# Moving PSUM evictions from ScalarE to VectorE in a mixture-of-experts decoder trunk

### What does this kernel compute?

```python
def swiglu(h, w1, w3, w2):
    return (jax.nn.silu(h @ w1) * (h @ w3)) @ w2

def moe_ffn(h, router_w, w1, w3, w2):
    ...
    logits = (t @ router_w).astype(f32)
    top_v, top_i = lax.top_k(logits, TOP_K)
    probs = jax.nn.softmax(top_v, axis=-1)
    gates = jnp.sum(jax.nn.one_hot(top_i, N_EXPERTS, dtype=f32) * probs[..., None], axis=1)
    out = jnp.zeros((B * L, D), f32)
    for e in range(N_EXPERTS):
        y = swiglu(t, w1[e], w3[e], w2[e]).astype(f32)
        out = out + gates[:, e:e + 1] * y
    return out.astype(h.dtype).reshape(B, L, D)
```

### What was edited?

`y_out` moves from ScalarE to VectorE, where it stands between the gate and `make_pick` in an expert's first step; its last call moves too. `slot_tokens` moves from the end of an expert's second step to its first, between the two `lo` of the `w2` units. The `hi` and `lo` of unit `EX_BASE + 2` move from the end of the last norm to later: `hi` to just before the first gather, `lo` to just after the first `slot_tokens`. Loops are rolled to match.

```diff
@@ scalar
             norm(3, lambda c: 16 + 8 * FF_STEPS + c + 1)
-            hi(EX_BASE + 2)
...
-            def y_out(it, i, ahead=4):
-
-                act.wait_ge(used, i * RAW + (FF_USED + ahead))
-                act.wait_ge(y_free, START + it)
-                for half in range(2):
-                    act.activation(y_f[:, 512 * half:512 * half + 512], ps[:, 3 + half, :],
-                                   ACT.Copy).then_inc(y_ready, 1)
-
...
-            def step(i, it=None):
-
-
-                unit(4, i)
-                if it is not None:
-                    y_out(it, i)
-                for j in range(1, 4):
+            def step(i):
+
+
+                for j in range(4):
                     unit(4 + j, i)
...
             def expert(b, e):
                 i = b * BLOCK_STEPS + e * EX_STEPS
-                step(i, b * EXPERTS + e)
-                with act.Fori(2, EX_STEPS) as s:
+                with act.Fori(1, EX_STEPS) as s:
                     step(i + (s - 1))
                 gather_high(b * EXPERTS + e + 1)
...
                 if isinstance(b, int):
+                    hi(EX_BASE + 2)
                     gather_high(0)
...
-            y_out(nb * EXPERTS, nb * BLOCK_STEPS, 0)
@@ vector
             norm(3, V_N2 + 8, split_it=False)
-            lo(EX_BASE + 2)
...
             make_pick(0, 0)
             slot_tokens(0, first=True)
+            lo(EX_BASE + 2)
...
+            def y_out(it, i, ahead=4):
+
+                dve.wait_ge(used, i * RAW + (FF_USED + ahead))
+                dve.wait_ge(y_free, START + it)
+                for half in range(2):
+                    dve.tensor_copy(y_f[:, 512 * half:512 * half + 512], ps[:, 3 + half, :]
+                                    ).then_inc(y_ready, 1)
+
...
                 gate(i, w3_used)
                 if it is not None:
+                    y_out(it, i)
                     make_pick(it + 1, e + 1)
                 for j in range(1, 4):
                     lo(EX_BASE + 4 + j, i)
                 turned_low(i)
                 lo(EX_BASE + 8, i)
+                if it is not None:
+                    slot_tokens(it + 1)
                 lo(EX_BASE + 9, i)
...
                 step(i, w3_used, it, e)
-                step(i + 1, (i + 1) * RAW + (FF_USED + 2))
-                slot_tokens(it + 1)
-                with dve.Fori(3, EX_STEPS) as s:
+                with dve.Fori(2, EX_STEPS) as s:
                     step(i + (s - 1), (i + (s - 1)) * RAW + (FF_USED + 2))
                 gather_low(it + 1)
...
+            y_out(nb * EXPERTS, nb * BLOCK_STEPS, 0)
             dve.wait_ge(margin_exp, 1)
```

### Where does the old version spend its time?

The page is one execution under the profiler, slowest core; times in us unless marked ns, Lnnn a source line. Parts: engine busy times, 40 slices in busy tenths (PEclk is TensorE's granted clock), DMA queues, the critical chain, the costliest instruction groups (busy, mean ns, idle before and its releaser), DMA issues.

```text
span 1613.4 us, 23226 instructions
## 1 busy us (share of the span) xinstructions
PE 1524.4 (94%) x8402; PEld 1315.6 (82%) x8402; DVE 1248.2 (77%) x1210; ACT 965.7 (60%) x821; POOL 54.4 (3%) x63
## 2 busy tenths in 40 slices
PE   6999899998999799999999999999999999999992
PEld 5999899998999778878878878878887887887881
DVE  4886766666777568888878888888887887887884
ACT  4455443335355357767767767776766776776771
POOL 3000100000000100000000000000000000000000
PEclk9998999999998799999999999999999999999996
DMA  9541665454442469999999999999999999999972
GB/s 298 170 140 43 215 209 181 157 191 136 142 131 68 176 230 378 356 333 377 362 342 355 374 341 358 372 350 345 377 353 312 384 359 344 367 357 342 380 266 95
DMA packets 215263, 446.32 MB, mean 277 GB/s; under 512 B 7464, under 2 KB 63200, under 8 KB 214952
## 3 DMA queue, kind: packets, MB, share of 16 engines
q1 hardware_dynamic: 208176, 421.59, 73.5%
q0 software_dynamic: 5904, 21.74, 3.6%
q10 hardware_dynamic: 1136, 2.36, 0.4%
HBM read 433.98 MB, written 11.75 MB: 276 GB/s over the span
## 4 chain that ended last, share of the span: by engine, by line
PE 91%; DVE 5%; ACT 2%; issue 1%; DMA 1%; ACTq 0%; SPq 0%; DVEq 0%; POOLq 0%
PE ps L1361 27%; PE ps L1362 27%; PE ps L1363 27%; DVE w_lo L805 2%; PE ps L1411 2%; PE ps L1674 2%; PE ps L1491 1%; ACT w_hi L507 1%; PE ps L1377 1%; PE ps L1511 1%; PE ps L1605 1%; PE ps L1647 1%; DVE x_tok L1342 0%; PE ps L1500 0%; DVE rstd L823 0%
## 5 line engine op out<-in xcount | busy, mean ns | idle before, releaser
L805 DVE TENSOR_TENSOR w_lo<-raw,w_hi 128x2048 fp32r<-128x2048 f32 x401 | 910.8, 2290 | 204.5 <-ACT w_hi L507 197.2
L507 ACT ACTIVATE w_hi<-raw 128x2048 fp32r<-128x2048 f32 x401 | 761.3, 1917 | 222.4 <-PE ps L1363 221.6
L1361 PE MATMUL ps<-w_hi,xg 128*128 128x512 f32 x896 | 365.6, 408 | 22.6 <-DVE w_lo L805 20.6
L1363 PE MATMUL ps<-w_hi,xg 128*128 128x512 f32 x896 | 359.6, 401 | 0.0
L1362 PE MATMUL ps<-w_lo,xg 128*128 128x512 f32 x896 | 359.4, 401 | 0.0
L1361 PE MATMUL ps<-h_hi,w_hi 128*128 128x264 f32 x736 | 216.4, 294 | 17.2 <-DVE h_lo L832 15.1
L1361 PEld LDWEIGHTS ps<-w_hi,xg 128*128 128x128 f32 x896 | 172.0, 192 | 66.4 <-DVE w_lo L805 24.2
L1363 PE MATMUL ps<-h_hi,w_lo 128*128 128x264 f32 x736 | 212.0, 288 | 0.0
L1362 PE MATMUL ps<-h_lo,w_hi 128*128 128x264 f32 x736 | 211.9, 288 | 0.0
L1363 PEld LDWEIGHTS ps<-w_hi,xg 128*128 128x128 f32 x896 | 171.5, 191 | 41.8
L1362 PEld LDWEIGHTS ps<-w_lo,xg 128*128 128x128 f32 x896 | 171.9, 192 | 38.0
(11 more groups left out here) (267 smaller groups left out, 1375.4 us busy)
## 6 DMA issues: line engine op xcount, KB each, us to landing
raw<-in_moe_w_dram SPq DMA_DIRECT2D x336, 1024.0 KB, 6.8
raw<-in_ffn_w_dram SPq DMA_DIRECT2D x33, 1024.0 KB, 5.4
raw<-in_w_in_dram SPq DMA_DIRECT2D x24, 1024.0 KB, 5.8
raw<-in_w_out_dram SPq DMA_DIRECT2D x8, 1024.0 KB, 5.2
hstate<-in_state_hgrn_dram POOLq DMA_DIRECT2D x2, 2048.0 KB, 12.1
out_dram<-hstate POOLq DMA_DIRECT2D x2, 2048.0 KB, 9.3
y_pair<-y_rows POOLq DMA_DIRECT2D x2, 1024.0 KB, 6.3
x_rows<-in_x_prompt_dram SPq DMA_DIRECT2D x1, 1024.0 KB
```

The costliest lines, as they stand in the source:

```text
L507: act.activation(w_hi[:, s, :], raw[:, r, :], ACT.Copy).then_inc(hi_made, 1)
L805: dve.tensor_tensor(w_lo[:, s, :], raw[:, r, :], w_hi[:, s, :].bitcast(F32), ALU.subtract).then_inc(split, 1)
L1361: pe.matmul(out, l_hi, r_hi, start=start, stop=False)
L1363: return pe.matmul(out, l_lo, r_hi, start=False, stop=stop)
```

### How long did it take before?

| | before |
|---|---|
| median of three runs | 1,611.98 us |
| profiled execution, its own time | 1,615.13 us |
| its span | 1,613.4 us |
| PE busy | 1,524.4 us (94%) |
| DVE busy | 1,248.2 us (77%) |
| ACT busy | 965.7 us (60%) |
| chain that ended last | PE 91%, DVE 5%, ACT 2% |
| `w_lo` on DVE, mean of 401 | 2.290 us |
| `w_hi` on ACT, mean of 401 | 1.917 us |

### What was predicted before the run?

TensorE was taken to set the pace in the expert stage, standing still only where an expert begins. 1612.0 + 3.2 (start of the experts) - 1.0 (eight experts) + 0.2 (last eviction) = 1614.4 us, range 1606 to 1623.

### Did it help?

The kernel now needs 1.6% more time.

| | before | after |
|---|---|---|
| median | 1,611.64 us (4 runs) | 1,638.41 us (4 runs, 1,635.68 to 1,640.79) |
| ratio to before | | 1.0162, 95% interval 1.0138 to 1.0185 |
| span of the profiled execution | 1,613.4 us | 1,634.9 us |
| PE busy | 1,524.4 us | 1,522.7 us |
| DVE busy | 1,248.2 us | 1,256.8 us |

A forecast was written before the change was run, and what follows sets the result against it.

The forecast's parts named there:

- the slot instructions must await TensorE's slot matmuls and cost roughly 0.3 us: Between the last two `w_lo` of an expert's first step, the moved slot instructions wait for TensorE's matmuls, costing roughly 0.3 us.
- Only 0.4 us is won per expert: Where an expert begins, `w_lo` of the step's second unit is ready at about 707.6 instead of 708.0.
- a wait of about 2.1 us still drops the clock: At each expert's start TensorE's wait, 2.58 us before, shortens to about 2.1 us and still drops its clock.
- The predicted loss of 3.2 us at the start of the experts: The late unit's subtraction ends at 565.9, moving the low gather from 564.19 to about 567.4: 3.2 us lost.
- The way to slower: Slot instructions hold TensorE at each first step's last unit, dropping the clock: 1.5 us eight times, 1626 us; slower 0.30.

### Why was the prediction wrong?

The prediction gave 1,614.4 us, no change, with 1,606 to 1,623 us as its range; the kernel took 1,638.41 us instead of 1,611.64, 1.62% slower.

**The main cause.** The slot instructions, moved between the last two `w_lo` subtractions of an expert's first step, wait there for the scatter of `y_f` to land, and the change made that scatter late. With the evictions on VectorE, GpSimd issues the scatter 0.4 us after a run of three 2.3 us subtractions has begun; it then spans 7.2 us instead of 1.0 and lands 14.5 us after its issue instead of 5.6. TensorE stops for the `w_lo` that stands behind the wait, 1.6 to 3.2 us at each of eight experts, 22.3 us together. Two runs show it. Issuing the scatter 0.6 us earlier, by putting the evictions ahead of the gate, gave 1,612.64 us. Leaving its issue inside the first subtraction, but putting 1.1 us of one-operand work behind that subtraction, cut the span to 2.75 us and gave 1,612.48 us. From the changed kernel to the one with the evictions first, the span fell by 24.1 us: TensorE's stops for `w_lo` by 39.1 - 18.3 = 20.8 us, and its busy time in the expert stage by 988.92 - 985.59 = 3.3 us. Those 3.3 us are two stretches at half clock more, one in an expert and one behind the last expert. Against the traced execution of the kernel before, the stops for `w_lo` grew by 39.1 - 20.6 = 18.5 us, and the start of the experts lost 3.6 us.

**The step that failed** was "the slot instructions must await TensorE's slot matmuls and cost roughly 0.3 us". They wait on two things: the matmuls, and `y_free`, which GpSimd gives when the scatter has landed, because they overwrite the row numbers that the scatter reads. The prediction never placed the scatter in time, though the diff moved its producer. The 0.3 us was right for a scatter on time: with the evictions ahead of the gate the slot instructions waited 1.1 us for the matmuls, and TensorE stopped 0.28 us. In the changed kernel they waited up to 4.0 us, and TensorE stopped up to 3.2 us.

**Neither half does it alone.** With only the slot instructions moved the kernel took 1,608.61 us, with a scatter of 0.99 us. With only the evictions moved it took 1,607.24 us; the scatter spanned 7.2 us, and the slot instructions came a step later and didn't wait. Only together do they lose.

**Why the scatter is slow.** While VectorE ran `w_lo = raw - w_hi`, both operands in SBUF, GpSimd's indirect DMA, which reads its row numbers from SBUF, didn't get done; it ended 0.87 us after the last subtraction of the run, or after the first where one-operand work followed it. The Trainium skill, "SBUF — State Buffer", section "Who interferes with whom", says that a VectorE instruction with two SBUF inputs contends with a GpSimd instruction that reads SBUF, and that issue order decides who blocks. The trace agrees: 0.99 us when issued 0.2 us ahead of the run, 7.2 us when issued 0.4 us behind its start. The same section says that `tensor_copy` was seen to stall DMA and `tensor_tensor` not; for this indirect scatter the measurement differs, and it decides. The runs tell the subtraction from a busy VectorE, since the one-operand maximum let the scatter through. That the second SBUF operand is what counts, and that the reason is a port, is the page's account and was not varied by itself.

**The evictions.** "Only 0.4 us is won per expert" held: the eight first stops fell from 20.6 to 16.8 us, 3.8 us in all, and moving the evictions alone gained 1,611.17 - 1,607.24 = 3.9 us (0.8 to 4.7 by the interval). The prediction also said that a wait of about 2.1 us still drops the clock. That held for the kernels with one long stop per expert: the clock fell behind seven of eight such stops with the evictions alone moved, and behind six of eight with only the slot instructions put back. In the changed kernel it fell behind one first stop of eight, but behind six of the eight second ones. Expecting all eight first stops to keep the clock, from one window of the changed kernel, is most of why the forecasts for three of the further kernels came out 6 to 12 us too low.

**The late unit.** The predicted loss of 3.2 us at the start of the experts held: with the slot instructions put back, the kernel took 1,610.46 us with the unit late and 1,607.24 us with it in its old place, 3.2 us. The subtraction ran at 561.62, before the block count and the memset, and the gather waited.

**The way to slower** that the prediction named was the right place, the last unit of the first step, but with the wrong cost: it priced a further clock drop, 1.5 us eight times, and gave 1,626 us. The clock cost nothing more. It fell eight times before (about 13.7 us in the expert stage) and seven times after (11.8 us). The stop itself, 22.3 us over eight experts, was the loss.

**What stays open.** The indirect gather, issued 0.8 us into the first of two subtractions run back to back, ended 0.8 us after the first, while the scatter waited out a run of three; why is not settled. After its span of 7.2 us the scatter needed another 7.3 us to land, against 4.3 us where it spanned 0.99 us; no run takes this apart. What decides behind which stop the clock falls is open too.

### What carries over to other kernels?

When an instruction moves, list every semaphore that it waits on and date each one in the trace, also those that had long been satisfied in the old place; then ask whether the same change moves what satisfies them. Where something waits for an indirect DMA from GpSimd, try to issue it ahead of a run of VectorE subtractions with both operands in SBUF, not into it: 0.6 us in the order of three small instructions was worth 26 us here. A part of a change is judged by a run with that part alone, since here two harmless parts made the loss together.

### What did the runs show of the hardware?

GpSimd's indirect scatter has a span of 0.98 to 1.01 us when no subtraction has begun before it, 2.75 us when it is issued 0.4 us into one two-operand subtraction of 2.29 us, and 7.2 us when issued 0.4 us into a run of three. A one-operand reduction on VectorE did not hold it up. TensorE at half clock behind a stop of 2.1 us lost about as much (1.7 us) as behind one of 2.6 us (1.5 us). The length of the stop alone doesn't decide whether the clock falls: behind stops of 2.58 us it fell at every expert in the kernel before, and only at every second one where the slot instructions alone were moved.
